# A hybrid encoder layer with a mixture of experts: router fed from unscaled sums, experts picked tile by tile, an early list for the first expert, six side products moved to the end

**Profile.** One profiled execution on the slowest core, in us unless ns is written; L12 is line 12 of the kernel. 1 busy time (PEld: TensorE's weight loads), 2 busy tenths in 40 slices (PEclk: granted clock), 3 DMA queues, 4 the chain that ended last, 5 costly groups with the idle time before them and its releaser, 6 DMA issues.

```text
span 1498.4 us, 22786 instructions
## 1 busy us (share of the span) xinstructions
PE 1361.8 (91%) x8365; PEld 580.3 (39%) x8366; DVE 427.0 (28%) x1073; ACT 232.6 (16%) x400; POOL 239.0 (16%) x223
## 2 busy tenths in 40 slices
PE   6999998987999899999989989989989999998687
PEld 3455554443333333333333333333333333333243
DVE  3022353354231322222232222242222222232123
ACT  2112324120110101101110111111101010111121
POOL 1000101223111112102111112111121111111200
PEclk9999998997999999999999999999999999999889
DMA  9400122054999999989999999999999999999711
GB/s 319 156 1 1 32 113 99 14 237 147 351 415 364 368 391 391 410 312 392 415 413 413 385 374 412 411 414 418 411 407 409 369 354 409 384 417 393 274 71 42
DMA packets 90546, 453.51 MB, mean 303 GB/s; under 512 B 22144, under 2 KB 24076, under 8 KB 41272
## 3 DMA queue, kind: packets, MB, share of 16 engines
q1 hardware_dynamic: 68432, 431.94, 71.2%
q0 software_dynamic: 19584, 16.86, 5.2%
q10 hardware_dynamic: 2504, 4.36, 0.8%
HBM read 447.81 MB, written 28.57 MB: 318 GB/s over the span
## 4 chain that ended last, share of the span: by engine, by line
PE 70%; DVE 4%; issue 4%; ACT 3%; DMA 2%; POOLq 0%; POOL 0%; ACTq 0%; DVEq 0%; SPq 0%
PE PS L656 66%; ACT XT L611 2%; PE PS L986 2%; DMA ring<-in_w_gu 2%; PE PS L876 1%; PE PS L664 1%; DVE XT L1378 1%; DVE XT L1384 1%; DVE XT L1375 1%; DVE XT L1381 1%; ACT XT L608 1%; DMA XS<-token_rows,scr 0%; DMA h<-sums 0%; DMA sums<-QK,scr 0%; ACT QK L490 0%
## 5 line engine op out<-in xcount | busy, mean ns | idle before, releaser
L656 PE MATMUL PS<-ring,VV 128*64 128x512 f32 (+1 forms) x4096 | 577.0, 491 | 4.1 <-DMA ring<-in_w_gu 2.1
L656 PE MATMUL PS<-ring,XT 128*32 128x256 f32 (+2 forms) x2496 | 502.4, 519 | 35.9 <-ACT XT L611 35.9
L656 PEld LDWEIGHTS PS<-ring,VV 128*64 128x64 f32 (+1 forms) x4096 | 203.1, 124 | 344.8 <-issue 301.9
L656 PEld LDWEIGHTS PS<-ring,XT 128*32 128x32 f32 (+2 forms) x2496 | 195.6, 138 | 302.7 <-issue 271.5
L443 POOL DMA_INDIRECT sums<-QK,scr x64 | 100.4, 1568 | 405.3 <-ACT QK L619 371.7
L1338 DVE CAST scr<-PS 128x5 bf16<-128x5 f32 x34 | 5.6, 166 | 450.6 <-PE PS L656 450.6
L1375 DVE TENSOR_SCALAR XT<-PS 128x512 f32<-128x512 f32 x64 | 41.2, 686 | 284.8 <-PE PS L656 284.8
L608 ACT ACTIVATE XT<-XT 128x512 f32<-128x512 f32 x64 | 39.3, 630 | 522.2 <-DVE XT L1375 522.2
L426 POOL DMA_INDIRECT XS<-token_rows,scr x34 | 38.9, 1145 | 485.8 <-PE PS L876 428.6
L611 ACT ACTIVATE XT<-PS 128x512 f32<-128x512 f32 x64 | 36.5, 596 | 160.9 <-PE PS L986 160.9
L618 ACT ACTIVATE QK<-PS,scr 128x512 f32<-128x512 f32 x32 | 22.0, 687 | 245.2 <-PE PS L656 245.2
(11 more groups left out here) (192 smaller groups left out, 746.5 us busy)
## 6 DMA issues: line engine op xcount, KB each, us to landing
ring<-in_w_gu SPq DMA_DIRECT2D x256, 1024.0 KB, 13.6
ring<-in_w_dn SPq DMA_DIRECT2D x128, 1024.0 KB, 12.6
ring<-in_w_in SPq DMA_DIRECT2D x5, 2048.0 KB, 16.2
ring<-in_w_out SPq DMA_DIRECT2D x2, 2048.0 KB, 14.2
ring<-in_w_ple_gate SPq DMA_DIRECT2D x1, 4096.0 KB, 13.5
h<-in_x SPq DMA_DIRECT2D x4, 512.0 KB, 4.8
token_rows<-XS ACTq DMA_DIRECT2D x4, 512.0 KB, 6.1
sums<-h ACTq DMA_DIRECT2D x1, 2048.0 KB, 20.1
```

The source lines that it names most:

```text
L656: return pe.matmul(dst, lhsT, rhs, start=start, stop=stop, skip_group_check=shared)
```

**Starting point.**

| What | Value |
|---|---|
| Median time | 1499.78 us (1493.63 to 1500.83) |
| Profiled execution, its own time | 1500.65 us |
| Its span in the trace | 1498.4 us |
| Granted TensorE clock, mean | 0.975 of full speed |
| TensorE busy | 1361.8 us (91%) |
| VectorE busy | 427.0 us (28%) |
| ScalarE busy | 232.6 us (16%) |
| GpSimd busy | 239.0 us (16%) |
| Moved by DMA | 453.51 MB, mean 303 GB/s |

**Reference program.**

```python
h = h + concat(rms_norm(y_a, g_a), rms_norm(y_b, g_b)) @ w_out   # y_a gated MLP, y_b attention

xn = rms_norm(h, g_moe)
logits = xn @ w_router + b_router            # 32 experts
top_v, top_i = lax.top_k(logits, 4)
gates = softmax(top_v)
...                                          # for each expert e, the rows xb that chose it:
hh = xb @ w_gu[e] + b_gu[e]                  # 1024 -> 2048
g, lin = jnp.split(hh, 2, axis=-1)
g = jnp.minimum(g, 7.0); lin = jnp.clip(lin, -7.0, 7.0)
y = (g * sigmoid(1.702 * g) * (lin + 1.0)) @ w_dn[e] + b_dn[e]
...
h = h + sum_k gates[k] * y[k]

gate = sigmoid(rms_norm(h, g_ple) @ w_ple_gate)
h = h + gate * (p @ w_ple)                   # p: 512 x 256
out = rms_norm(h, g_final)
```

**Change tried.**

1. The router no longer reads scaled rows. `h` is transposed as it is, the router's weights are scaled by `g_moe` once, and each token's logits are multiplied by its 1/rms afterwards. Tiles 0 to 2 are transposed between the products of `out_projection`, the logits of tile 3 are made in two halves from a buffer of their own.
2. `pick_experts(j)` picks the four experts tile by tile and makes the mask by comparisons that add up; the gates are an exponential over all 32 columns times the mask, and come after the first expert's token list has been made.
3. Rows and sums are stored tile by tile, where the sums went in one store of 2 MB.
4. The right half of W_out is loaded to the buffer of the attention's values (in two pieces, once the attention and the spatial gating are through with it), so that chunks 0 and 1 of the first expert can be loaded in the attention. Chunks 6 and 7 are loaded once the last token rows are stored.
5. Two of the eight `p @ w_ple` products stay ahead of the loop, six stand behind it. There, `h` is transposed without scaling and the sigmoid takes 1/rms as its scale.
6. The loops over the possible 15 extra items test groups of four.

```diff
+        N_EARLY = 2
...
-        W_U, W_VA, W_V, W_Q, W_K, W_OA, W_OB = (block_at(s) for s in (8, 10, 0, 2, 4, 6, 0))
+        W_U, W_VA, W_V, W_Q, W_K, W_OA = (block_at(s) for s in (8, 10, 0, 2, 4, 6))
+        W_OB = VV.rearrange("p a b n -> p (a b) n")
...
-            load_block("ob", W_OB, wout_v[:, :, 512:1024])
+            for c in (0, 1):
+                sp.dma_start(chunk_dst(c), chunk_src(0, c)).then_inc(arrived[c], 16)
...
+            sp.wait_ge(S["pv_done"], 32)
+            sp.dma_start(W_OB[:, NT:KD, :], wout_v[:, NT:KD, 512:1024]).then_inc(blk_in["ob"], 16)
             sp.wait_ge(S["unit_done"], N_SGU)
+            sp.dma_start(W_OB[:, 0:NT, :], wout_v[:, 0:NT, 512:1024]).then_inc(blk_in["ob"], 16)
+            sp.wait_ge(S["xs_ready"], 7)
             sp.dma_start(pnat, p_v).then_inc(S["p_in"], 16)
-            sp.wait_ge(S["pv_done"], 32)
             sp.dma_start(wple_sb, wple_v).then_inc(S["wple_in"], 16)
-            sp.wait_ge(S["unit_done"], 32)
-            for c in (0, 1, 6, 7):
-                sp.dma_start(chunk_dst(c), chunk_src(0, c)).then_inc(arrived[c], 16)
             sp.wait_ge(S["bias_part"], 3)
             for c in (10, 11):
+                sp.dma_start(chunk_dst(c), chunk_src(0, c)).then_inc(arrived[c], 16)
+            sp.wait_ge(S["unit_done"], 32)
+            sp.wait_ge(xs_stored[NT - 1], 16)
+            for c in (6, 7):
                 sp.dma_start(chunk_dst(c), chunk_src(0, c)).then_inc(arrived[c], 16)
...
+            def store_rows(j):
+                act.wait_ge(S["xs_ready"], 2 * NT + j + 1)
+                act.dma_start(rows_v[:, j, :], XS[:, j % 2, :]).then_inc(xs_stored[j], 16)
+                act.wait_ge(S["h_ready"], 2 * j + 2)
+                act.dma_start(sums_v[:, j, :], h[:, j, :]).then_inc(S["h_stored"], 16)
...
+            act.wait_ge(S["h_ready"], 2 * NT - 1)
+            act.wait_ge(S["sq_ready"], SQ.index((4, 2)) + 1)
+            act.activation(scr[:, 0:512], h[:, NT - 1, 0:512], ACT.Square, accum_out=sshalf[:, :])\
+               .then_inc(S["half_ready"], 1)
+            act.wait_ge(S["ht_done"], 2 * NT - 1)
+            act.activation(HT3[:, 0:NT, :], PAIR[1][:, 0:NT, :], ACT.Copy).then_inc(S["ht_act"], 1)
+            store_rows(2)
+            act.wait_ge(S["h_ready"], 2 * NT)
+            square(h[:, NT - 1, 512:1024], 4, NT - 1, scr[:, 512:1024])
...
-                    act.activation(sg[:, c, :], bank(4 + c), ACT.Sigmoid).then_inc(S["sg_ready"], 1)
-
-            for j in range(NT):
+                    act.activation(sg[:, c, :], bank(4 + c), ACT.Sigmoid, scale=rstd[:, 5, j:j + 1]).then_inc(S["sg_ready"], 1)
+
+            for u in range(N_EARLY, 7):
+                ple_evac(u)
+            tail_square(5, 0)
+            ple_evac(7)
...
-                pe.wait_ge(S["xs_ready"], n + 1)
+                if n < 2 * NT:
+                    pe.wait_ge(S["xs_ready"], n + 1)
+                else:
+                    pe.wait_ge(sum_in[n - 2 * NT], 16)
                 if n >= 2:
                     pe.wait_ge(S["tp_evac"], n - 1)
                 for k in range(KD):
-                    xs = XS if n < 12 else XS2
-                    last = pe.transpose(PAIR[n % 2][:, k, :], xs[:, n % 2, k * P:(k + 1) * P], ident[:, :])
+                    rows = XS[:, n % 2, k * P:(k + 1) * P] if n < 2 * NT else h[:, n - 2 * NT, k * P:(k + 1) * P]
+                    last = pe.transpose(PAIR[n % 2][:, k, :], rows, ident[:, :])
...
+            def transpose_h(j, half):
+                pe.wait_ge(S["h_ready"], 2 * j + half + 1)
+                if j < 2:
+                    pe.wait_ge(S["tp_evac"], 7 + j)
+                else:
+                    pe.wait_ge(S["ht_dve"], j - 1)
+                    pe.wait_ge(S["ht_act"], j - 1)
+                for k in range(half * NT, half * NT + NT):
+                    last = pe.transpose(PAIR[j % 2][:, k, :], h[:, j, k * P:(k + 1) * P], ident[:, :])
+                last.then_inc(S["ht_done"], 1)
+
+            def logits_of_last(half):
+                pe.wait_ge(S["ht_dve" if half else "ht_act"], NT)
+                for k in range(half * NT, half * NT + NT):
+                    last = mm(lg3_ps, HT3[:, k, :], wr[:, k, :], k == 0, k == KD - 1, True)
+                if half:
+                    last.then_inc(S["lg3_done"], 1)
+
+            transpose_h(0, 0)
+            transpose_h(0, 1)
             out_projection(2)
...
-
-            pe.wait_ge(S["p_in"], 16)
+            transpose_h(1, 0)
+            transpose_h(1, 1)
+            LAST = N_SGU + 2 * (NT - 1)
+            pe.wait_ge(S["tp_evac"], 2 * NT)
+            unit(LAST, tile_of(NT - 1), cols_of(W_OA), ks=range(NT))
+            transpose_h(2, 0)
+            transpose_h(2, 1)
+            unit(LAST, tile_of(NT - 1), cols_of(W_OA), ks=range(NT, KD))
+            pe.wait_ge(S["wr_scaled"], 1)
             pe.wait_ge(S["cb_ready"], NH)
-            for k in range(2):
-                for j in range(NT):
-                    last = pe.transpose(bank(6 + k)[:, j * P:(j + 1) * P], pnat[:, j, k * P:(k + 1) * P], ident[:, :])
-            last.then_inc(S["pT_done"], 1)
-            out_projection(3)
+            pe.wait_ge(S["y_ready"], 32)
+            pe.wait_ge(S["ht_dve"], 3)
+            pe.wait_ge(S["ht_act"], 3)
+            narrow(wr, E, NT - 1, S["lpart_done"])
+            unit(LAST + 1, tile_of(NT - 1), cols_of(W_OB), ks=range(2))
+            fold(E, NT - 1, S["lpart_ready"], lg_ps, S["lg_done"])
+            transpose_h(NT - 1, 0)
...
+            pe.wait_ge(S["p_in"], 16)
+            for k in range(2):
+                for j in range(NT):
+                    last = pe.transpose(bank(k)[:, j * P:(j + 1) * P], pnat[:, j, k * P:(k + 1) * P], ident[:, :])
+            last.then_inc(S["pT_done"], 1)
...
+            pe.wait_ge(S["narrowed"], 2)
+            for j in range(NT):
+                for i in range(j + 1):
+                    if i == j:
+                        if j == NT - 1:
+                            for n in range(NT - 1):
+                                mm(cnt_ps, onesb, Mb[:, n, :], n == 0, False)
+                        pe.wait_ge(S["route_step"], step(f"m{TOPK - 1}of{j}"))
+                    mm(rank_ps[:, j, :], trib if i == j else onesb, Mb[:, i, :], i == 0, i == j)
+            last = mm(cnt_ps, onesb, Mb[:, NT - 1, :], False, True)
+            last.then_inc(S["rank_done"], 1)
+
+            pe.wait_ge(S["route_step"], step("sel0"))
+            for j in range(NT):
+                last = mm(idx_ps[:, 0:2], selm[:, j, :], dcur[:, j, 0:2], j == 0, j == NT - 1)
+            last.then_inc(S["first_done"], 1)
             pe.wait_ge(S["pT_ready"], 1)
...
-                for u in us:
-                    ple_product(u)
-                transpose_tile(n)
-            pe.wait_ge(S["tp_evac"], 12)
-            pe.wait_ge(S["pw_evac"], 5)
-
...
-            ple_product(5)
-            ple_product(6)
-
-            pe.wait_ge(S["narrowed"], 2)
-            pe.wait_ge(S["route_step"], step("mb"))
-            for j in range(NT):
-                for i in range(j + 1):
-                    mm(rank_ps[:, j, :], trib if i == j else onesb, Mb[:, i, :], i == 0, i == j)
-            for j in range(NT):
-                last = mm(cnt_ps, onesb, Mb[:, j, :], j == 0, j == NT - 1)
-            last.then_inc(S["rank_done"], 1)
+            for u in range(N_EARLY):
+                ple_product(u)
...
             with pe.Fori(0, E) as i:
                 kind = pe.value_load(kind_i[0:1, bass.ds(i, 1)], min_val=0, max_val=SMALL)
@@ -1035,18 +1114,26 @@
                         item(i, LARGE)
             pe.wait_ge(S["route_step"], step("nov_i"))
             nov = pe.value_load(nov_i[0:1, 0:1], min_val=0, max_val=EXTRA)
-            with pe.Fori(0, EXTRA) as j:
-                with pe.If(j < nov):
-                    item(j + E, LARGE)
-
+            with pe.Fori(0, (EXTRA + 1) // 4) as g:
+                with pe.If(g * 4 < nov):
+                    with pe.Fori(0, 4) as r:
+                        with pe.If(g * 4 + r < nov):
+                            item(g * 4 + r + E, LARGE)
+
+            pe.wait_ge(S["act_ready"], (nov + E) * 2 + 1)
+            for u in range(N_EARLY, 7):
+                ple_product(u)
+            transpose_tile(2 * NT)
+            ple_product(7)
             pe.wait_ge(S["wpg_in"], 16)
-            transpose_tile(12)
-            for j in range(NT):
-                if j + 1 < NT:
-                    transpose_tile(12 + j + 1)
-                pe.wait_ge(S["tp_evac"], 12 + j + 1)
+            for j in range(NT):
+                pe.wait_ge(S["tp_evac"], 2 * NT + j + 1)
                 for c in range(2):
                     unit(32 + 2 * j + c, tile_of(j), lambda k: wpg_sb[:, k, c * 512:(c + 1) * 512])
...
+            def take_h(j):
+                dve.wait_ge(S["ht_done"], 2 * j + 1)
+                dve.tensor_copy(XT[:, 0:NT, j * P:(j + 1) * P], PAIR[j % 2][:, 0:NT, :]).then_inc(S["ht_dve"], 1)
+
```

(135 more changed lines are left out.)

165 lines of the change are left out of this document (74 added, 91 removed).

**After the run.** New time over old: 0.9878, so faster.

The changed kernel took 1479.51 us (median of 4, 1478.78 to 1482.47), the unchanged one beside it 1500.25 us: a ratio of 0.9878, 95% interval 0.9851 to 0.9905. The medians lie 20.7 us apart; the kernel before took 1498.32 us (median of 13) and 1495.55 us (median of 19) in the two later groups of runs, against which 1479.51 us would be 18.8 and 16.0 us less.

The account below looks back on a forecast made before the run. The prediction took a serial chain ahead of the first expert as critical, then a loop with busy DMA engines, shifted whole. 1499.8 - 13.5 (head) - 3 (tail) = 1483.3 us; it predicted 1483.5 us, range 1476 to 1492.

Parts of the forecast that it names:

- The sum for the head: Between the last output projection and the first expert's first item: 13.5 us gained, the gather's data moving 14 us earlier.
- The end of the projection: Ahead of the loop: with transposes and logits of three tiles moved ahead, the output projection was estimated to end at 318.7 us.
- The last two picks: Behind the projection: two picks of eight small steps each, at 0.14 to 0.3 us a step, ending near 324.6 us.
- The first token list: Behind the picks, ahead of the first gather: rank and list were to end near 328 us.
- The last rows' store: Ahead of the first gather: rows scaled near 323 us, store needing 6.1 us, so the gather is released near 330.
- From the gather's issue to the first gate product: Ahead of the first item: the 9.5 us from the gather's data moving stay, perhaps with 0.5 us of contention from chunks 6 and 7.
- the gain of 3 us behind the loop: From the sums' landing to the gate products: eight transposes and one p product, about 3 us, stand between; 3 us gained.
- the p products fit into the idle time: Behind the loop: five p products, 8.6 us, fit in the idle time before the sums land.
- the loop neither gains nor loses: The expert loop, with DMA engines busy nine tenths or more of nearly every slice, shifts whole, neither shorter nor longer.

**Why the prediction was right, and where a step of it failed.**

**The main cause: the first expert starts 13.2 us earlier (342.19 us for 355.38), and that passes whole to the end.** The prediction put it at 13.5 us. The stretch from the end of the output projection to the first expert's first product (the head) is 22.5 us long where it was 40.2; the projection itself ends 4.6 us later, since the transpositions of `h` now stand between its products. The pass-through was tested: with 24 matrix products that nobody reads put into the head, the head grew by 20.1 us and the loop of 1054 us became no shorter (1055.7), so nothing was made up in it.

**That the time came near the forecast is luck in part.** Of the 17.7 us between the two traces, the earlier start makes 13.2, the loop 4.6 and the stage behind the loop -0.1, where 13.5, 0 and 3 were forecast: a loop that happened to be shorter stood in for the missing 3 us. The medians lie 20.7 us apart (1500.25 and 1479.51) where 16.5 were forecast, and 16.0 or 18.8 against the kernel before as it ran in the two later groups. What the change is worth beyond the 13.2 us is not settled by these runs.

**What the head's gain is made of.** With six of the eight `p @ w_ple` products (the p products) alone taken out of the head of the kernel before, it fell from 40.2 to 33.7 us: 6.5 us. With the picks of three tiles put back behind the projection and the gates ahead of the first list, the new head grew from 22.5 to 31.2 us: 8.7 us. If the two add up, which no run tested, they make 15.2 of the 17.8 us; the other 2.6, with the 4.6 us by which the projection ends later, belong to the rest (unscaled rows, stores tile by tile), which no run took alone. So that rest, net, gained nothing that is shown here, though the early picks need the transpositions that it moves ahead.

**The sum for the head was right because errors inside it cancelled: the gather was issued 15.1 us earlier (330.46 us for 345.56) where 14 were forecast, and what follows it took 1.9 us longer where 0.5 were.**
- The end of the projection was estimated at 318.7 us and came at 319.7. TensorE idled for 1.6 us ahead of the logits, behind one multiplication on VectorE that took 6.51 us, where the same form took 0.75 elsewhere, while GpSimd worked on the biases beside it (the changed kernel's two rows, then the kernel before):

```profile
300.99 6.01 POOL L422 TENSOR_TENSOR ring<-ring,scr 32x3072 f32<-32x3072 f32 x1
...
301.05 6.51 DVE L1159 TENSOR_SCALAR XS<-h,rstd 128x1024 f32<-128x1024 f32 x1 [0.66 <-POOL rstd L402]
```

```profile
301.07 6.48 DVE L1073 TENSOR_SCALAR XS<-h,rstd 128x1024 f32<-128x1024 f32 x1 [0.66 <-POOL rstd L393]
```

  It had been there before (6.48 us), off the path. The Trainium skill, "SBUF — State Buffer", section "Terms", says that these two engines share a pair of ports that one holds for a whole instruction; the trace agrees, with 6.51 us beside GpSimd's 6.01.
- The last two picks were put at 3.0 us together and took 5.0 (321.8 to 326.8 us), of which 0.75 is the scaling of the last rows between them. The first token list came at 329.4 us, where 328 was forecast.
- The last rows' store was priced at 6.1 us, as before, and was to release the gather at 330. It landed in 2.7 us, and the token list at 329.4 was what released the gather. This made up for the late list.
- From the gather's issue to the first gate product 9.8 us had passed before; it was to be 0.5 us more and became 11.7:

```profile
330.46 1.25 POOL L435 DMA_INDIRECT XS<-token_rows,scr  x1 [7.93 <-issue]
...
337.10 1.10 PE L957 MATMUL PS<-ident,XS 128*128 128x128 f32 x8 [0.43 <-DVE scr L1438]
```

  The rows took 5.7 us to land, where they had taken 4.28, and the list of the second expert, behind the two early p products (5.58 us, the most of it at half clock), held the transposition for 0.9 us more; the transposition itself, at 1.1 us for 1.95, gave 0.8 back. Chunks 6 and 7 are asked for at 327.4 us, 3 us ahead of the gather. In the four traces where they were so close the gather took 5.7, 5.7, 6.7 and 6.8 us; in the changed kernel with the picks and gates late, where they had landed before it was issued, 4.4, and in the three traces of kernels without such loads just ahead of it, 4.3. So the loads beside it cost it 1.3 to 2.5 us and not 0.5, as far as runs that also differ in other things show it.
- TensorE stood still for 2.3 us just ahead of the first gate product, 1.9 before, and 0.2 both in the kernel before with six products moved and in the changed kernel with 24 products more. What sets this no run shows.

**The step that failed is the gain of 3 us behind the loop: it was 0 (84.56 us for 84.44).** The prediction took away the scaling ahead of the transpositions and counted the eight transpositions and the last p product at about 3 us from the landing of the sums to the gate products. They took 5.2, because both ran at half clock: 1.97 us for the transpositions and 3.62 for a product that takes 1.88 at full clock. The kernel before had shown it: its sixteen transpositions there took 3.27 us, where eight take 0.87 at full clock. TensorE had been busy with five products until 1405.10 us and then idled for 3.9; the granted clock was 1.00 up to there and 0.50 (1.2 of 2.4 GHz) from the landing on. That is 2.2 of the missing 3 us; the 1.0 us of gain that was left at the first gate product went to a transposition that now stands between the gate products (0.87 us). With the last p product, too, moved ahead of the landing, TensorE idled for 2.1 us, the transpositions took 1.09 and the gate products came 2.5 us after the landing, though the clock fell for the 3.6 us behind them and the stage kept only 1.3 us of it. With no p product ahead of the loop and seven ahead of the landing, it idled for 0.33 us, nothing fell, and the stage took 81.8 us. The Trainium skill, "TensorE: Matmul & The Clock Gate", section "Part 1: The HAM clock gate", says that the clock has these two rates and takes the lower one when the array has been idle. The traces agree in the rates and for the idle stretches of 3.9 and 0.33 us; behind the 2.1 us the clock held for the transpositions (1.09 us) and fell about when the gate products began, after 1.4 us more of idling.

**That the p products fit into the idle time was right, for a reason that the prediction did not name.** It was silent on the grouped loops. Moved alone, with 15 single tests of skipped items left on TensorE, the products made the stage behind the loop 9.3 us longer, and the kernel took 1495.75 us, 0.9985 of the time before. Testing TensorE's skipped items in groups of four took away the 8.48 us that it had stood still; 5.0 us of single tests were then left on ScalarE, and the stage was still 5.0 us longer than before. Before the change such tests ran while the sums were being scattered, and cost nothing.

**That the loop neither gains nor loses holds within the spread of single executions.** In the two traces it is 4.6 us shorter after. Whole loop, before and after, then one item of the same work in each (stretch: us, busy us and instructions by engine, granted clock, DMA share, GB/s):

```profile
355.40:1414.00 1058.60, 981.03 (x7134) 385.69 (x7134) 278.06 (x711) 134.25 (x205) 190.18 (x131) 0.98 0.98 388
```

```profile
342.20:1396.20 1054.00, 975.41 (x7134) 383.37 (x7135) 277.11 (x710) 134.29 (x205) 189.71 (x130) 0.99 0.98 390
```

```profile
718.45:752.81 34.36, 33.64 (x260) 13.51 (x260) 8.56 (x23) 3.52 (x7) 4.86 (x4) 0.95 1.02 413
```

```profile
701.66:734.31 32.65, 31.94 (x260) 12.98 (x260) 8.55 (x22) 3.51 (x7) 4.85 (x4) 1.00 1.02 413
```

The 7134 matrix instructions are the same; TensorE is busy for 5.6 us less. The item takes 32.65 us at a clock of 1.00, and 34.36 with a mean of 0.95. Such dips fall on different items in each trace. In the kernel before with only the p products moved, whose items are unchanged, the loop took 1053.4 us. Over eight traces it lay between 1048.7 and 1058.6, with a mean of 1054.1 in the three kernels with the old head and 1052.6 in the five with the new one. So these 4.6 us belong to the spread of single executions as far as the runs show; that the change lowers the number of dips is not excluded.

**What to carry to other kernels.**

Where a serial chain of small steps stands ahead of a long stream, its length went one to one into the time here, and the gain comes from making parts of the chain while the big products before it still run. Work moved into an idle stretch has to be followed on every engine that touches it: what was hidden there before (tests of skipped loop items, a clock that has fallen, an engine's queue) becomes visible: the tests kept TensorE still for 8.5 us in the kernel in which only the products were moved, the fallen clock took 2.2 of the 3 us that the last stage was to gain. And what stands right behind an idle stretch of TensorE of some 4 us, as here, is best priced at half clock, or the stretch filled to its end.

**What the runs showed of the hardware that was not expected.**

- With 15 single tests of skipped, large loop bodies TensorE stood still for 8.48 us (0.57 each), with 16 such tests ScalarE for 5.0 us (0.31 each). This is no fixed price: in groups of four, TensorE's four tests took less than 0.1 us of its time in the changed kernel, where four at 0.57 would take 2.3. Why they are so cheap no run shows.
- In the same kernel with 24 products more ahead of the loop, the four tests came with 13.11 us of standing still and four more loads of 16 KB of instructions. The Trainium skill, "Runtime: NRT & Kernel Launch", section "Instruction fetch mechanics", says that instructions come in blocks of 16 KiB and that a taken branch to a block that is not held waits for its load; the trace agrees in the size (0.08 MB in five loads). If the loads are what TensorE waited for, each added one cost about 3.3 us (13.11 by 4, an estimate). So the length of the code ahead of a loop moved a stage by 9 us here, and the loads are the likely cause.
- Four of the profiled executions had a mean granted clock of 0.72 between 15 and 45 us, where the kernels before and after had 1.00, and reached the end of the projection 1.7 to 2.4 us later for the same code. The changed kernel with the 24 products more reached it 2.3 us earlier than without them, also for the same code, with a mean clock of 0.94 between 250 and 275 us for 0.86. Stages measured from a common event are free of that.
